# Change of mixers in a three-block forward pass: next weight tile split ahead of the last norms, second mixer's raw output weights in the residual's room, last scan in another order

## The chip, the cores and the metric

One core of one Trainium2 chip runs the whole program in one launch. The metric is the device time of one execution in microseconds (us); every kernel is run several times and the median counts.

## The reference, cut to what matters

1024 tokens of width 1024 pass through a gated delta-rule mixer (GDN, 8 heads), a gated linear-attention mixer (GLA, 4 heads) and a block of attention and feed-forward. All of it is float32. Around the change:

```python
for i in range(DEPTH):
    y = gdn_mixer(x, ...) if i == 0 else gla_mixer(x, ...)
    x = layer_norm(DEEP_ALPHA * x + y, ln_g[i], ln_b[i])
...
def gla_mixer(x, w_in, w_gk_up, b_gk, norm_w, w_out):
    p = x @ w_in
    ...
    o = gla_chunked(q, k, v, gk)
    o = gated_rmsnorm(o, norm_w, gate)
    return o @ w_out
...
h = concat([zeros, meta, x]); hn = rms_norm(h, attn_norm_g)
proj = hn @ w_in_2
```

## The kernel before, in words

The program is written as one instruction list for each engine (`pe_program` TensorE, `act_program` ScalarE, `dve_program` VectorE, `pool_program` GpSimd, `sp_program` SyncE, which issues the DMAs). Each list is in order, and waits on named events, such as `("pl", 49)`. So the order in which a list is written is the order in which that engine works, and an instruction that waits holds everything behind it on its engine.

**Precision.** Each float32 product is made of three matmuls: high part by high, low by high, high by low. So each operand is first split: ScalarE copies it into a rounded high part (`split` L1338, event `ph`; `weight_high`, `turned_high`), and VectorE or GpSimd subtracts that from the raw value to give the low part (`split` L1955 or L2823, event `pl`; `weight_low`, `turned_low`).

**Stages.** The input projections come in tiles of 128 columns, numbered u: 0 to 47 for GDN (four groups g = 0 to 3 of 12 tiles), 48 to 72 for GLA (tile 48 is the low-rank gate, then groups g = 4 and 5), 73 to 100 for the attention block. `half(u, b, hf)` (L632 to L635) multiplies tile u with one half of the tokens: 24 matmuls, 16 for tile 48. A group projects its tiles, does its chunk-local work (`decay`, `tee`, or `tees`), and then its scan: ten steps `scan_step(g, n)` or `scan_step2(g, n)`. Step n carries the state of chunk n, turns the normed output of chunk n-1 (`turn_out2`, L933), and multiplies the output of chunk n-2 with the group's output weights (`out_half`, L805 to L807: 12 matmuls for each half of the columns). The result is added to the residual row tile `y[:, n, :]` (`add_half`, L2162 and L2164).

**One step of a GLA scan.** TensorE makes the output of chunk n (L951, L954). VectorE copies it out (L2285). ScalarE sums its squares (`head_squares`, L1469). GpSimd makes the factor (`head_norm`, L2729 and L2680, event `hn`). VectorE multiplies (`head_scale`, L2134, two instructions, event `og`). TensorE turns it (L933), VectorE applies gate and weight (`gated`, L2145), ScalarE and VectorE split it (L1449, L2151). The four quarter tiles of each half of the output weights are split too: ScalarE's L1444 in steps 0 and 1, VectorE's L2156 in step 0 after `head_scale`, GpSimd's L2724 in step 1 after `head_norm`.

**The norms.** In the last group of each mixer (g = 3 and g = 5) the layer norm follows the rows as they are finished: VectorE's statistics (`layer_stats`, L2172, L2175), GpSimd's reciprocal root (`layer_rstd`, four small instructions from L2749 to L2755), ScalarE's scaling (`layer_scale`, L1462), GpSimd's gain and shift (`layer_affine`, L2759 and L2761; the last two or three rows on VectorE, L2320 and L2322). After GDN the normed rows are turned by TensorE (`norm`, L837), and split by ScalarE (L1499) and VectorE (`norm_split`, L2181) into the inputs of the next projection. After GLA a second norm stands between (`norm2`: ScalarE's L1605 and L1607, GpSimd's L2816, TensorE's L972), and then ScalarE's `spread` (L1613) and VectorE's L2331 split it (event `xbl`).

**Memory that orders the work.** The raw output weights lie in `wo`, which is the upper half of `xT`. The split parts of the projection tiles (`PW`) lie in the same place. So in the kernel before, SyncE waits for a group's last projection (tile 60 or 72) before it fetches the group's output weights (`out_weights_in`). The residual `y` is free through much of group 4 (its rows are in HBM then, and pass through three places at its start), and for a time in group 5, before `rows_back(5)` fetches them.

## Time and profile before

| | us |
|---|---|
| median of 3 runs | 3355.32 |
| lowest and highest run | 3351.07, 3356.76 |
| the profiled execution: device time | 3351.76 |
| its span, first to last instruction | 3350.0 |
| TensorE busy in the span | 3205.6 |
| mean granted TensorE clock | 0.981 |

The span runs from the first instruction that was recorded to the last; device time is 1.8 us longer. In the rows below DVE is VectorE, ACT is ScalarE, POOL is GpSimd, PE is TensorE, and L933 is line 933 of the kernel before.

### The profile page before, as it was taken

The page shows a single profiled execution, that of the slowest core. Times are in us where ns is not written, and L with a number is a line of the kernel's source. Part 1 is how long each engine was busy: PE and PEld are TensorE (multiplying, and loading weights), DVE is VectorE, ACT ScalarE, POOL GpSimd, SP SyncE. Part 2 cuts the span into 40 slices and gives each one's busy share as a digit, 9 for nine tenths or more (in the row PEclk, how much of TensorE's full clock was granted, in tenths as well). Part 3 has the DMA queues.
Part 4 walks back from the last instruction along what each step waited for, and adds up shares of the span by engine and source line. Part 5 has one row for each costly group of instructions (what it writes and reads, how often), then busy time and mean ns, then how long its engine had stood idle before and what let it go on. Part 6 is the DMA issues. An engine that isn't in the chain of part 4 may idle for free.

```text
span 3350.0 us, 48536 instructions
## 1 busy us (share of the span) xinstructions
PE 3205.6 (96%) x19989; PEld 2651.2 (79%) x19989; DVE 1698.0 (51%) x3486; ACT 1203.4 (36%) x2403; POOL 548.2 (16%) x797
## 2 busy tenths in 40 slices
PE   8999999999999989899889999899999999999998
PEld 6888888888887767787667788778888788888886
DVE  3544445354454736536653898676653343334234
ACT  4542443344344433323452132566622311111113
POOL 0230131122022513203342132000020000000000
PEclk9999999999999989999989999999999999999999
DMA  3113112211311021131112132100043311111111
GB/s 104 39 39 120 38 46 73 72 33 53 111 65 39 20 91 45 70 138 33 51 66 77 58 94 82 45 1 1 1 176 114 120 51 51 44 45 51 51 51 51
DMA packets 59479, 210.12 MB, mean 63 GB/s; under 512 B 7015, under 2 KB 11721, under 8 KB 54522
## 3 DMA queue, kind: packets, MB, share of 16 engines
q1 hardware_dynamic: 59258, 207.02, 17.7%
q8 instruction: 157, 2.57, 0.3%
q14 instruction: 64, 0.52, 0.1%
HBM read 161.91 MB, written 45.09 MB: 62 GB/s over the span
## 4 chain that ended last, share of the span: by engine, by line
PE 88%; DVE 4%; ACT 4%; POOL 2%; issue 1%; DMA 1%; SPq 0%; POOLq 0%; DVEq 0%; ACTq 0%
PE pp L632 11%; PE pp L633 11%; PE pp L635 11%; PE pp L1238 9%; PE pp L1239 9%; PE pp L1240 9%; PE pp L805 2%; PE pp L807 2%; PE pp L806 2%; PE pp L1211 2%; PE pp L1195 2%; PE pp L763 1%; PE pp L733 1%; PE pp L747 1%; PE pp L1203 1%
## 5 line engine op out<-in xcount | busy, mean ns | idle before, releaser
L632 PE MATMUL pp<-gx_hi,pw_hi 128*128 128x512 f32 x1504 | 616.0, 410 | 22.0 <-DVE pw_lo L1955 22.0
L635 PE MATMUL pp<-gx_hi,pw_lo 128*128 128x512 f32 x1504 | 593.5, 395 | 0.0
L633 PE MATMUL pp<-gx_lo,pw_hi 128*128 128x512 f32 x1504 | 593.1, 394 | 0.0
L632 PEld LDWEIGHTS pp<-gx_hi,pw_hi 128*128 128x128 f32 x1504 | 286.8, 191 | 87.4 <-DVE pw_lo L1955 22.7
L635 PEld LDWEIGHTS pp<-gx_hi,pw_lo 128*128 128x128 f32 x1504 | 286.2, 190 | 62.7
L633 PEld LDWEIGHTS pp<-gx_lo,pw_hi 128*128 128x128 f32 x1504 | 287.2, 191 | 55.1
L1238 PE MATMUL pp<-mix_hi,wt_hi 128*128 128x512 f32 x704 | 274.1, 389 | 2.8 <-DVE arena L2616 1.6
L1239 PE MATMUL pp<-mix_lo,wt_hi 128*128 128x512 f32 x704 | 273.9, 389 | 0.0
L1240 PE MATMUL pp<-mix_hi,wt_lo 128*128 128x512 f32 x672 | 261.4, 389 | 0.0
L1928 ACT ACTIVATE xT<-pp 128x1024 f32<-128x1024 f32 x22 | 22.6, 1029 | 535.3 <-PE pp L1240 535.3
L2648 DVE TENSOR_TENSOR xT<-xT,pp 128x1024 f32<-128x1024 f32 x22 | 26.9, 1221 | 368.7 <-ACT xT L1928 368.7
L1955 DVE TENSOR_TENSOR pw_lo<-arena,pw_hi 128x1024 fp32r<-128x1024 f32 x68 | 83.2, 1223 | 210.2 <-ACT pw_hi L1339 210.2
L1238 PEld LDWEIGHTS pp<-mix_hi,wt_hi 128*128 128x128 f32 x704 | 132.1, 188 | 30.5 <-DVE arena L2616 1.8
L1239 PEld LDWEIGHTS pp<-mix_lo,wt_hi 128*128 128x128 f32 x704 | 132.1, 188 | 27.4
L1240 PEld LDWEIGHTS pp<-mix_hi,wt_lo 128*128 128x128 f32 x672 | 126.1, 188 | 26.2
L2635 DVE TENSOR_TENSOR y_ffn<-y_ffn,pp 128x512 f32<-128x512 f32 x176 | 115.7, 683 | 57.4 <-PE pp L1240 56.5
L2917 POOL TENSOR_SCALAR small<-small 128x1 f32<-128x1 f32 x16 | 3.1, 192 | 821.8 <-ACT xT L1850 723.0
L1238 PE MATMUL pp<-wt_hi,a_hi 128*128 128x512 f32 x336 | 132.1, 393 | 0.0
L1239 PE MATMUL pp<-wt_lo,a_hi 128*128 128x512 f32 x336 | 131.0, 390 | 0.0
L1240 PE MATMUL pp<-wt_hi,a_lo 128*128 128x512 f32 x336 | 130.8, 389 | 0.0
L1339 ACT ACTIVATE pw_hi<-arena 128x1024 fp32r<-128x1024 f32 x68 | 71.7, 1055 | 159.4 <-PE pp L635 121.8
L2441 DVE TENSOR_SCALAR_CACHE_REDUCE xT<-y,small 128x656 bf16<-128x656 f32 (+1 forms) x124 | 128.5, 1092 | 0.0
(510 smaller groups left out, 6819.9 us busy)
## 6 DMA issues: line engine op xcount, KB each, us to landing
arena<-in_tiles_dram SPq DMA_DIRECT2D x73, 512.0 KB, 3.5
arena<-in_units_dram SPq DMA_DIRECT2D x33, 1024.0 KB, 4.8
y_scratch<-y SPq DMA_DIRECT2D x48, 512.0 KB, 2.9
y<-y_scratch SPq DMA_DIRECT2D x40, 512.0 KB, 4.4
xT<-in_tiles_dram SPq DMA_DIRECT2D x27, 512.0 KB, 4.2
xT<-in_w_outs_dram SPq DMA_DIRECT2D x12, 1024.0 KB, 7.1
arena<-gates_scratch SPq DMA_DIRECT2D x16, 512.0 KB, 3.7
xT<-in_wall_dram SPq DMA_DIRECT2D x3, 2048.0 KB, 9.7
```

The source lines that it names most:

```text
L632: mm(b[:, hs], wh[:, c], X[0][:, k, hs], k == 0, False)
L633: m = mm(b[:, hs], wh[:, c], X[1][:, k, hs], False, both and k == 7)
L635: m = mm(b[:, hs], wl[:, c], X[0][:, k, hs], False, k == 7)
L805: mm(b, hi[:, t, :], wh, t == 0, False)
L806: mm(b, hi[:, t, :], wl, False, False)
L1238: mm(o, l[0][:, c], r[0][:, d], first, False)
L1239: mm(o, l[0][:, c], r[1][:, d], False, False)
L1240: return mm(o, l[1][:, c], r[0][:, d], False, last)
L1339: act(parts(u)[0], tile_place[u], ACT.Copy).then_inc(*did("ph", u))
L1955: tt(lo, tile_place[u], hi.bitcast(F32), ALU.subtract).then_inc(*did("pl", u))
L2441: i_ = ts(vis[i], work[i], thr[:, i - 1:i] if bit < 31 else 0.0, None, ALU.is_ge, ALU.add, accum_out=count[:, i - 1:i])
L2635: tt(yv, yv, at("dn", j, n, hf), ALU.add).then_inc(*did("yd", j, n, hf))
```

## The change

It moves work at three places.

1. **From GDN to GLA.** On TensorE the five norms that ran in scan steps 4 to 8 of group 3 run in steps 5 to 9. The bank for tile 49 is taken only after the first half of tile 48 has run, and the norms get four banks where they had two. ScalarE and VectorE split tile 49 before the last layer scale, gain and shift. GpSimd does the gain and shift of row 5 in step 8, before the reciprocal root of row 6.
2. **Output weights of groups 4 and 5.** The raw weights are fetched into `y`, early (at tile 55 and at tile 64), not into `xT` after the last projection. Half of the rows that came back at tile 64 comes back when the weights have been split. The first halves of the weights are split by ScalarE at the end of the projections; on VectorE their low parts stand before `head_scale` of step 0, and on GpSimd those of the second halves in step 0, right after `head_norm`.
3. **Scan of group 5.** GpSimd's gain stands before `head_norm` and its shift after it. VectorE's `norm2` and ScalarE's `spread` move ahead in the step, VectorE's gain and shift of rows 5 and 6 behind the last statistics, and TensorE's `norm2(4)` behind the last `out_half`.

```diff
@@ out_weights
+            if g == 4:
+                return in_two(y_flat[:, 3072:7168][:, c]), in_two(wo_lo[:, c]), in_two(wo_hi[:, c])
-            return in_two(wo[:, c]), hi, in_two(wo_lo[:, c])
+            return in_two((y_flat[:, 4096:8192] if g == 5 else wo)[:, c]), hi, in_two(wo_lo[:, c])
@@ TensorE, scan_step (ScalarE and VectorE alike)
-                if g == 3 and 4 <= n < 9:
-                    norm(n - 4)
+                if g == 3 and n >= 5:
+                    norm(n - 5)
@@ TensorE, scan_step2
-                if g == 5 and n == 9:
-                    norm2(4)
                 if n >= 2:
                     for hf in range(2):
                         out_half(g, n - 2, hf, range(4))
-                if g == 5 and 5 <= n < 9:
+                if g == 5 and n >= 5:
                     norm2(n - 5)
@@ TensorE, start of group 4
-                R["n"] = Ring([2, 3, 4, 5] if g == 5 else [4, 5])
+                R["n"] = Ring([2, 3, 4, 5] if g == 5 else [4, 5, 6, 7])
-                    got = [place_(R["p"], ("proj", 48), ("low",)), place_(R["p"], ("proj", 49), ("pq", 4, 0))]
+                    got = {}
                     for hf in range(2):
-                        for u, b in zip((48, 49), got):
-                            run(half(u, b, hf))
+                        for u in (48, 49):
+                            if hf == 0:
+                                got[u] = place_(R["p"], ("proj", u), ("low",) if u == 48 else ("pq", 4, 0))
+                            run(half(u, got[u], hf))
                         if hf == 0:
                             for n in range(5, 8):
                                 norm(n)
@@ ScalarE
-                ac.wait_ge(("d", "wo", g, hf), high_free(g))
+                ac.wait_ge(("d", "wo", g, hf), ("proj", 60, 1) if g == 4 else high_free(g))
@@ values2, at its end
+                for t in range(4):
+                    weight_high(g, t, 0)
@@ scan_step2
+                if g == 5 and n >= 6:
+                    spread(n - 6)
                 if 1 <= n < 9:
                     turned_high(g, n - 1)
                 if n < 8:
                     head_squares(g, n, ob2, at("o", g, n), None)
-                if n < 2:
+                if n == 0:
                     for t in range(4):
-                        weight_high(g, t, n)
+                        weight_high(g, t, 1)
...
-                if g == 5 and n >= 6:
-                    spread(n - 6)
@@ start of group 4 (VectorE alike, with layer_affine(6))
+                    split(49, ended(4))
                     layer_scale(7, "la")
-                    split(49, ended(4))
@@ VectorE, scan_step2
+                if g == 5 and n >= 6:
+                    norm2(n - 6)
                 if n >= 2:
                     add_half(g, n - 2, 0)
-                if n < 8:
-                    head_scale(g, n, ob2)
                 if n == 0:
                     for t in range(4):
                         weight_low(g, t, 0)
+                if n < 8:
+                    head_scale(g, n, ob2)
...
-                if g == 5 and n == 9:
-                    layer_affine(5, *last_rows)
-                    layer_affine(6, *last_rows)
                 if n >= 2:
                     add_half(g, n - 2, 1)
                 if g == 5 and n >= 2:
                     layer_stats(n - 2, 5, "lb")
-                if g == 5 and n >= 6:
-                    norm2(n - 6)
+                if g == 5 and n == 9:
+                    layer_affine(5, *last_rows)
+                    layer_affine(6, *last_rows)
@@ GpSimd, scan_step
-                if g == 3 and n >= 4:
+                if g == 3 and 4 <= n < 9:
                     layer_affine(n - 4, ...)
+                if g == 3 and n == 8:
+                    layer_affine(5, ...)
@@ scan_step2
                 if g == 5 and 4 <= n < 9:
-                    layer_affine(n - 4, ...)
+                    layer_gain(n - 4, ...)
                 if n < 8:
                     head_norm(g, n)
-                if n == 1:
+                if g == 5 and 4 <= n < 9:
+                    layer_shift(n - 4, ...)
+                if n == 0:
                     for t in range(4):
                         weight_low(g, t, 1)
@@ SyncE, group 4 and 5
                     if u == 55:
                         row_in(4, 0)
                         row_in(4, 1)
+                        out_weights_in(4)
                     if u == 64:
-                        rows_back(5)
-                sp.wait_ge(("proj", 60 if g == 4 else 72, 1))
-                out_weights_in(g)
+                        rows_back(5, range(4))
+                        out_weights_in(5)
+                if g == 5:
+                    sp.wait_ge([("wol", 5, t, hf) for t, hf in some_weights])
+                    rows_back(5, range(4, 8))
```

`layer_gain` and `layer_shift` are the two halves of GpSimd's `layer_affine`, one multiplication and one addition of a 128x1024 tile.

## Rows read from the trace of the kernel before

**Rows 1.** The page, busy time of the engines.
```profile
PE 3205.6 (96%) x19989; PEld 2651.2 (79%) x19989; DVE 1698.0 (51%) x3486; ACT 1203.4 (36%) x2403; POOL 548.2 (16%) x797
```
**Rows 2.** Waits of PE: waiter, releaser, us in total, times, longest.
```profile
PE pp L933 <- DVE arena L2134: 23.9, 6, 8.8
```
**Rows 3.** Stretches: length, busy of PE, PEld, DVE, ACT, POOL, clock, DMA.
```profile
1180.00:1220.00 40.00, 34.41 (x126) 25.66 (x127) 14.37 (x19) 13.39 (x15) 0.27 (x2) 0.79 0.35 131
1376.00:1386.00 10.00, 1.16 (x8) 0.83 (x7) 7.88 (x12) 5.77 (x13) 4.15 (x5) 0.77 0.17 64
```
**Rows 4.** Timeline of PE from GDN to GLA: start, length, instruction, [idle before, releaser].
```profile
1163.94 1.09 PE L837 MATMUL pp<-consts,y 128*128 128x128 f32 x8 [2.60 <-POOL y L2761]
1171.37 0.47 PE L632 MATMUL pp<-gx_hi,pa_hi 128*128 128x512 f32 x1 [0.87 <-DVE y L2164]
1182.78 0.80 PE L632 MATMUL pp<-gx_hi,pw_hi 128*128 128x512 f32 x1 [7.52 <-DVE pw_lo L1955]
...
1196.37 0.50 PE L632 MATMUL pp<-gx_hi,pa_hi 128*128 128x512 f32 x1 [0.81 <-DVE gx_lo L2181]
```
**Rows 5.** Timeline of ACT, then DVE, then POOL in the same place.
```profile
1164.63 1.09 ACT L1499 ACTIVATE gx_hi<-pp 128x512 fp32r<-128x512 f32 x2 [3.47 <-PE pp L837]
1171.23 1.24 ACT L1462 ACTIVATE y<-y,small 128x1024 f32<-128x1024 f32 x1 [4.57 <-POOL small L2755]
1180.43 1.04 ACT L1339 ACTIVATE pw_hi<-arena 128x1024 fp32r<-128x1024 f32 x1
...
1171.26 1.29 DVE L2172 BATCH_NORM_STATS2 small<-y 128x6 f32<-128x512 f32 x2
1181.50 1.23 DVE L1955 TENSOR_TENSOR pw_lo<-arena,pw_hi 128x1024 fp32r<-128x1024 f32 x1 [3.58 <-ACT pw_hi L1339]
1193.56 1.29 DVE L2181 TENSOR_TENSOR gx_lo<-pp,gx_hi 128x512 fp32r<-128x512 f32 x2 [0.78 <-ACT gx_hi L1499]
...
1161.21 2.67 POOL L2761 TENSOR_TENSOR y<-y,arena 128x1024 f32<-128x1024 f32 x1
1169.71 0.21 POOL L2749 TENSOR_SCALAR small<-small 128x1 f32<-128x1 f32 x1 [5.83 <-DVE small L2175]
```
**Rows 6.** Timeline of the start of group 4's scan: PE, DVE, ACT, POOL.
```profile
1376.23 0.60 PE L933 MATMUL pp<-consts,arena 128*128 128x128 f32 x4
1385.67 1.11 PE L933 MATMUL pp<-consts,arena 128*128 128x128 f32 x4 [8.84 <-DVE arena L2134]
...
1374.96 0.61 DVE L2134 TENSOR_SCALAR arena<-arena,small 128x256 f32<-128x256 f32 x2 [1.48 <-POOL small L2680]
1376.86 2.50 DVE L2156 TENSOR_TENSOR wo_lo<-xT,wo_hi 128x512 fp32r<-128x512 f32 x4 [1.28 <-ACT wo_hi L1444]
1382.99 2.62 DVE L2134 TENSOR_SCALAR arena<-arena,small 128x256 f32<-128x256 f32 x2 [0.88 <-POOL small L2680]
...
1370.47 1.02 ACT L1548 ACTIVATE xT<-pp 128x1024 f32<-128x1024 f32 x1 [0.26 <-PE pp L635]
1376.19 2.19 ACT L1444 ACTIVATE wo_hi<-xT 128x512 fp32r<-128x512 f32 x4 [2.36 <-DMA xT<-in_w_outs_dram]
...
1382.93 5.04 POOL L2724 TENSOR_TENSOR wo_lo<-xT,wo_hi 128x512 fp32r<-128x512 f32 x4
```
**Rows 7.** Timeline of POOL in step 5 of group 5's scan.
```profile
1673.04 2.41 POOL L2759 TENSOR_TENSOR y<-y,arena 128x1024 f32<-128x1024 f32 x1
...
1678.61 0.73 POOL L2680 TENSOR_TENSOR small<-small,consts 128x2 f32<-128x2 f32 x1
```
**Rows 8.** Timeline of the end of group 5: PE, DVE, ACT.
```profile
1728.82 0.77 PE L632 MATMUL pp<-gx_hi,pe_hi 128*128 128x512 f32 x1 [6.06 <-DVE gx_lo L2331]
1747.73 0.50 PE L632 MATMUL pp<-gx_hi,pe_hi 128*128 128x512 f32 x1 [1.40 <-DVE gx_lo L2331]
...
1721.90 1.23 DVE L2322 TENSOR_TENSOR y<-y,arena 128x1024 f32<-128x1024 f32 x1
...
1743.30 4.25 ACT L1613 ACTIVATE gx_hi<-pp,small 128x128 fp32r<-128x128 f32 x16 [0.32 <-PE pp L972]
```

More of the change, by code:

```diff
@@ L1490, in scan_step @@
                     head_squares(g, n, ob, o1s, pj(tmp16)[:, n, :])
-                if g == 3 and 4 <= n < 9:
-                    norm(n - 4)
+                if g == 3 and n >= 5:
+                    norm(n - 5)
                 if n == 8:
@@ L2123, in scan_step @@
                     split(12 * g + 12)
-                if g == 3 and 4 <= n < 9:
-                    norm_split(n - 4)
+                if g == 3 and n >= 5:
+                    norm_split(n - 5)
                 if g == 3 and n >= 2:
@@ L2337, in dve_program @@
                 if g == 4:
+                    split(49)
                     layer_affine(6, gdn_rows, [("d", "lng"), ("d", "lnb")], "la", "yn")
-                    split(49)
                     layer_affine(7, gdn_rows, [("d", "lng"), ("d", "lnb")], "la", "yn")
@@ L2738, in scan_step @@
             def scan_step(g, n):
-                if g == 3 and n >= 4:
+                if g == 3 and 4 <= n < 9:
                     layer_affine(n - 4, gdn_rows, [("d", "lng"), ("d", "lnb")], "la", "yn")
+                if g == 3 and n == 8:
+                    layer_affine(5, gdn_rows, [("d", "lng"), ("d", "lnb")], "la", "yn")
                 if n < 8:
@@ L2757, in layer_affine, with layer_gain, layer_shift @@
             def layer_affine(n, rows, loads, name, done):
+                layer_gain(n, rows, loads, name)
+                layer_shift(n, rows, name, done)
+            def layer_gain(n, rows, loads, name):
                 po.wait_ge((name + "n", n), *loads)
                 tt(y[:, n, :], y[:, n, :], rows[0], ALU.mult).then_inc(*did(name + "m", n))
+            def layer_shift(n, rows, name, done):
                 po.wait_ge((name + "m", n))
@@ L2799, in scan_step2 @@
                 if g == 5 and 4 <= n < 9:
-                    layer_affine(n - 4, gla_rows, [("d", "ln1g"), ("d", "ln1b")], "lb", "yn2")
+                    layer_gain(n - 4, gla_rows, [("d", "ln1g"), ("d", "ln1b")], "lb")
                 if n < 8:
                     head_norm(g, n)
-                if n == 1:
+                if g == 5 and 4 <= n < 9:
+                    layer_shift(n - 4, gla_rows, "lb", "yn2")
+                if n == 0:
                     for t in range(4):
@@ L2948, in out_weights_in @@
             def out_weights_in(g):
+                raw = y_flat[:, 3072:7168] if g == 4 else y_flat[:, 4096:8192] if g == 5 else wo
                 for hf in range(2):
                     c = slice(hf * 512, hf * 512 + 512)
-                    move(wo.rearrange("p (t c) -> p t c", t=4)[:, :, c], I["w_outs"][g].rearrange("p (t c) -> p t c", t=4)[:, :, c],
+                    move(raw.rearrange("p (t c) -> p t c", t=4)[:, :, c], I["w_outs"][g].rearrange("p (t c) -> p t c", t=4)[:, :, c],
                          f"wo{hf}", "d", "wo", g, hf)
@@ L2971, in rows_through, with rows_back @@
                         row_in(g + 1, n - 6)
-            def rows_back(g):
+            def rows_back(g, some):
                 sp.wait_ge(ended(g), [("yst", g - 1, n) for n in range(8)])
-                for n in range(8):
+                for n in some:
                     move(y[:, n, :], y_dram[n], f"yr{n % 4}", "yin", g, n)
@@ L2998, in sp_program @@
                     if u == 40:
-                        rows_back(3)
+                        rows_back(3, range(8))
                 sp.wait_ge(("proj", 12 * g + 11, 1))
```

2 lines of the change are left out of this document (1 added, 1 removed).

## The prediction

> **What bounds the kernel now.** I read the page first: TensorE works 3205.6 of 3350.0 us [rows 1]. So all that any order of work can win is some 144 us of idle TensorE, plus what a low clock costs. The list of TensorE's waits, then its timeline, say where that idle time is. It stands at three places that the diff touches. From GDN to GLA there are waits of 2.60, 0.87, 7.52 and 0.81 us before the second half of tile 48 begins at 1196.37 [rows 4]. At the starts of both GLA scans `turn_out2` waits for `head_scale`, 8.84 us in group 4 [rows 6] and about as much in group 5; that pair is most of the 23.9 us in six waits [rows 2]. At the end of group 5 there are 6.06 us before tile 73 and 1.40 before its second half [rows 8]. Around the first place the granted clock averages 0.79, around the second 0.77 [rows 3]: part of the time TensorE runs at 1.2 GHz and not at 2.4. So a wait costs more than its own length. Everything between these places is a queue of matmuls without gaps, so a gain there is carried to the end.
>
> **A. From GDN to GLA.** I follow the five engines to the one point where both orders meet, the start of tile 48's second half.
>
> TensorE: the third norm stands where the fourth stood, and its row is long ready. So the 2.60 goes, and its eight transposes (1.09) start at 1163.94 - 2.60 = 1161.3. The 24 output matmuls behind them took from 1165.0 to 1170.5, 5.5 us. Then come the fourth norm's transposes, moved behind them, 1.09, and tile 48's first half at 1161.3 + 1.1 + 5.5 + 1.1 = 1169.0. It needs no wait for the last `add_half` any more (0.87), and takes 1182.78 - 7.52 - 1171.37 = 3.9: done at 1172.9 [rows 4].
>
> Tile 49's split is what it then needs. GpSimd makes gain and shift of row 5 at once behind row 4's, from 1163.9 to 1168.9 (2.41 [rows 7] and 2.67). The reciprocal root of row 6 took from 1169.71 to 1171.2; it needs VectorE's statistics too, which come earlier with the 2.60, so I take 1168.9 + 1.5 = 1170.4. ScalarE scales row 6 (1.24), copies norm 4 (1.09) and splits tile 49 (1.04): 1173.8. VectorE has in its queue the norm's split from 1172.3 (1.29), the last statistics (1.29 and 0.2), and only then tile 49's low part (1.23): 1176.3 [rows 5]. So a wait remains, 1176.3 - 1172.9 = 3.4 us for 7.52. This is what is late next.
>
> The first half of tile 49 then takes 5.5 at full clock: 1181.8. VectorE's gain and shift of rows 6 and 7, moved behind the split, are four instructions of 1.23 [rows 8] and done at 1181.2, just before TensorE asks for them. The three norms have four banks now. So VectorE's three splits, not the waits for banks, set the pace: first copy 0.55 after 0.5 of transposes, then 3 x 1.29, with the last half tile not needed at once, 1186.1. Before: 1196.37. **Gain 10.3**. The clock: half of what it costs here should go with half of the idle time, but I let the new 3.4 us pay for that and add only 0.2: 10.5. Bounds: 6, if the clock is low from 1172 on (40 matmuls, 0.2 us each more), and 14, if 3.4 us cost no clock and the statistics come sooner. SyncE's queue moves along (tile 50 waits for the last two norms, then the eight row stores).
>
> **B and C. Starts of the scans of groups 4 and 5.** The eight weight pieces wait for a DMA until 1376.19, and VectorE's low parts (2.50) then hold up `gated`. Next, `head_scale` of step 1 took 2.62 for 0.61, because GpSimd had begun its low parts 0.06 us before [rows 6]. The change takes the DMA out of it (SyncE issues it five tiles ahead of group 4's last, eight ahead of group 5's; there it displaces as many bytes of rows from the same place in the queue). It puts the other two against step 0 instead. Step by step in group 4: ScalarE's four high parts (2.19) follow its copy that ends at 1371.5, so `head_squares` starts 0.75 late, and `hn` comes at 1374.96 + 0.75 = 1375.7. VectorE does its low parts from 1373.5 to 1376.0. GpSimd begins its low parts at 1375.7, right behind `hn`, and so `head_scale` of step 0, at 1376.0, is blocked as it was in step 1: 1378.3. The row turns at 1378.4, not at 1376.23. `gated` follows at 1379.0, not behind VectorE's low parts at 1379.3. From there to `head_scale` took 3.7: 1382.7, now without GpSimd (1375.7 + 5.04 = 1380.7), 0.61. `turn_out2` of step 1 at 1383.4, not at 1385.67. **Gain 2.3**, and 0.6 for a shorter low clock: 2.9 each. Most of the 8.84 us was never the DMA. Bounds: 0 (GpSimd's small `hn` is slowed too) and 5.5 (no blocking, no low clock).
>
> Behind it, SyncE now waits for the last low part, some 10 us into group 5's scan (1380.7 - 1370.5), before it fetches rows 4 to 7, the norm's gain and shift and tile 73. They are asked for from step 4 on; I cost that at nothing, covered by steps 1 to 3, and at 5 us or so if it isn't.
>
> **D. Scan of group 5 and its end.** GpSimd's 2.41 and 2.67 stood before `hn` in each step from 4. Now only the gain does. But the shift starts at the end of `hn`, at the time when VectorE gets `head_scale`, and that pair blocks [rows 6]. From the start T of the gain, at 1673.04, `hn` ended at 1679.34, T + 6.3 [rows 7], and `head_scale` 0.6 later, T + 6.9. Without the shift `hn` ends at T + 3.6; the shift then runs until T + 6.2, and `head_scale` ends at T + 6.6, about 0.4 after it. So the steps gain 0.3 each, some 0.8 in all. At the end TensorE no longer waits for row 4's norm before the last `out_half`, and VectorE's low parts for tile 73 come before the four 1.23s [rows 8]. So tile 73 starts some 10 us sooner. But it only runs into the next wait. The second half of tile 73 needs the last low parts, and these hang on a chain of ScalarE (L1605, L1607, splits, `spread`, ending with 4.25 us for the last two rows), which starts with row 5's gain and shift on VectorE. These stand behind the last statistics now: 1722.1 by the same steps, for 1723.1 [rows 8]. **Gain 1.8** of the 10, counting one us of waits inside the chain. Bounds: -3 (the chain later by the two pieces of 1.29 ahead of it) and 9 (no blocking in four steps).
>
> **Sum.** 10.5 + 2.9 + 2.9 + 1.8 = 18.1. The profiled execution took 3351.8, so 3333.7. It lies 3.6 below the median of the runs, 3355.3; on the median's basis the forecast is 3337.2.
>
> **A rule weighed.** The rows have GpSimd starting 0.06 us before VectorE, and VectorE at four times its length [rows 6]. The Trainium skill (SBUF — State Buffer, "Who interferes with whom") says that of two such instructions the one that starts first holds the shared ports for its whole length, and that the order decides who blocks. By that rule VectorE could also come first, and GpSimd's shift would wait 0.6 for it; that is the first rival below, which works from the rows alone.
>
> **Rivals.**
> *Larger: `head_scale` gets in before the shift.* Then steps 4 to 8 lose their waits, the rest of the 23.9 us after the two long ones, 23.9 - 17.6 = 6.3 [rows 2], B and C gain 1.0 more each, the chain at the end follows by another 1: 18.1 + 6.3 + 2 + 1 = 27, 3328. Against it: in the one pair that the trace shows, GpSimd won.
> *No change: the clock takes it back.* Idle time in more and shorter pieces, with transposes between, could keep the clock low as long as before. Then A gives 6, B and C give 0, D loses 1: 3350. For it: 0.79 and 0.77 now [rows 3]; against it: the sum of the waits falls by more than half.
> *Slower: the last scan becomes serial.* If from step 4 to 9 `spread` (2.15 per row, half of 4.25 [rows 8]) and VectorE's `norm2` (2.1), moved ahead, are waited for in each step, and the shift in full (2.67), a step is longer by up to 6.9; six steps, 41 us, from which TensorE's own work of the steps hides a third: 27. With A, B and C: 3355.3 - 16.3 + 27 = 3366. It decides once a step takes over 14 us. Against it: `norm2` fits into the time in which `head_scale` is blocked anyway.
>
> **How the numbers follow.** Forecast 3337 (own range 3331 to 3343), chance 0.62. Larger gain 0.17, no change 0.16, slower 0.05. A measurement of this kernel tells 0.2% (6.7 us) from no change. All of the first two cases are faster, and a quarter of the third: 0.83. The rest of the third is the same, 0.12. The range reaches from the larger case's middle less its own 2 us to the third's upper part: 3326 to 3348; some 0.15 lies outside.
>
> **What would show it.** Right: tile 49 waits 3 to 4 us, not 7.5, and tile 48's second half starts 10 us sooner counted from the last GDN matmul; `head_scale` of step 0 of groups 4 and 5 takes over 2 us, that of step 1 0.6; in steps 4 to 7 it starts with the shift and takes over 2 us; tile 73 starts 8 to 12 us sooner, its second half only 1 to 3 (beyond the gains ahead of it). Wrong: a `head_scale` of 0.6 beside a shift, a clock under 0.8 from GDN to GLA, or steps of over 12 us in the last scan.

## The result and the profile after

| | before | after |
|---|---|---|
| median of the runs, us | 3355.89 (4 runs) | 3337.64 (4 runs, 3333.65 to 3340.6) |
| the profiled execution, us | 3351.76 | 3333.65 |
| its span, us | 3350.0 | 3331.9 |
| mean granted TensorE clock | 0.981 | 0.983 |

The ratio is 0.9948, 95% interval 0.9931 to 0.9965. The change is faster by 18.3 us, and the forecast was 3337.

Line numbers have moved by 2 to 14: L935 is what L933 was, L2138 is L2134 (`head_scale`), L634 is L632, L972 is `norm2` in both. The kernels of the experiments have line numbers of their own, a few lines off. The page of the changed kernel, busy time, beside [rows 1]:

```profile
PE 3199.8 (96%) x19989; PEld 2649.1 (80%) x19989; DVE 1699.8 (51%) x3486; ACT 1201.2 (36%) x2403; POOL 548.3 (16%) x797
```

TensorE has the same 19989 instructions and works 5.8 us less on them: that part of the 18.1 us is a low clock that lasts shorter. The other 12.3 are idle time. The list of TensorE's waits (us in all, times, longest), beside [rows 2]:

```profile
PE pp L935 <- DVE arena L2138: 17.2, 7, 4.4
...
PE pp L972 <- DVE gx_lo L2335: 2.6, 2, 2.3
PE pp L972 <- ACT arena L1611: 2.4, 1, 2.4
```

The two waits of nearly 9 us are two of 4.4 and two of 2.1 to 2.2 now. At the end of group 5 the 6.06 us ahead of tile 73 [rows 8] are gone from the list, and shorter waits stand there: 2.6 and 2.4 before the transposes of rows 5 to 7 (L972). The stretches of [rows 3], taken 11 us sooner (length, busy of PE, PEld, DVE, ACT, POOL, clock, DMA):

```profile
1169.00:1209.00 40.00, 34.34 (x138) 26.00 (x137) 20.02 (x28) 15.54 (x18) 5.54 (x9) 0.87 0.38 139
1365.00:1375.00 10.00, 3.38 (x15) 2.47 (x14) 6.96 (x12) 2.20 (x8) 6.07 (x6) 0.76 0.00 0
```

From GDN to GLA the clock averages 0.87 for 0.79. At the start of group 4's scan it is as low as before (0.76 for 0.77) while TensorE waits, but for less time (6.8 us from 1370.1, for 10.2 from 1381.3).

**From GDN to GLA.** Timeline of PE, then ACT, DVE and POOL, beside [rows 4, 5]:

```profile
1176.00 0.77 PE L634 MATMUL pp<-gx_hi,pw_hi 128*128 128x512 f32 x1 [4.16 <-DVE pw_lo L1959]
1187.33 0.50 PE L634 MATMUL pp<-gx_hi,pa_hi 128*128 128x512 f32 x1 [1.14 <-DVE gx_lo L2185]
...
1172.38 1.05 ACT L1341 ACTIVATE pw_hi<-arena 128x1024 fp32r<-128x1024 f32 x1
...
1163.52 2.52 DVE L1957 TENSOR_TENSOR pa_hi<-arena,pa_hi 128x128 fp32r<-128x128 f32 x1 [1.64 <-ACT pa_hi L1341]
1172.03 1.29 DVE L2185 TENSOR_TENSOR gx_lo<-pp,gx_hi 128x512 fp32r<-128x512 f32 x2 [2.20 <-ACT gx_hi L1501]
1173.24 1.28 DVE L2176 BATCH_NORM_STATS2 small<-y 128x6 f32<-128x512 f32 x2
1174.67 1.18 DVE L1959 TENSOR_TENSOR pw_lo<-arena,pw_hi 128x1024 fp32r<-128x1024 f32 x1
...
1163.50 2.39 POOL L2769 TENSOR_TENSOR y<-y,arena 128x1024 f32<-128x1024 f32 x1
1174.85 1.08 POOL L2755 TENSOR_SCALAR small<-small 128x1 f32<-128x1 f32 x1 [4.60 <-DVE small L2179]
```

The 2.60 and 0.87 us are gone, the 7.52 is 4.16, and the second half of tile 48 starts 9.0 us sooner. Tile 49's low part stands in VectorE's queue behind a norm's split and the last statistics, as the forecast had it. Not foreseen: the low part of tile 48 (L1957) took 2.52 us; GpSimd's new gain of row 5 had begun 0.02 us before it. When the same kernel was run again (`changed_again` below), VectorE was 0.03 us ahead there:

```profile
1162.77 0.29 DVE L1957 TENSOR_TENSOR pa_hi<-arena,pa_hi 128x128 fp32r<-128x128 f32 x1 [1.59 <-ACT pa_hi L1341]
...
1162.80 2.52 POOL L2769 TENSOR_TENSOR y<-y,arena 128x1024 f32<-128x1024 f32 x1
```

So which of the two starts first decides the 2.2 us, and it falls either way in one and the same program. Of the ten profiled kernels with part A, GpSimd is first in six (2.52 or 2.53 us for the low part) and VectorE in four (0.29 or 0.30). TensorE loses nothing by it: eight of the ten are alike up to group 4's scan, and their way there (column A of the table below) takes 210.6 to 212.3 us in the one case and 210.6 to 212.0 in the other.

**Start of group 4's scan.** Timeline of PE, DVE, ACT and POOL, beside [rows 6]:

```profile
1367.67 0.66 PE L935 MATMUL pp<-consts,arena 128*128 128x128 f32 x4 [2.18 <-DVE arena L2138]
1372.77 1.11 PE L935 MATMUL pp<-consts,arena 128*128 128x128 f32 x4 [4.44 <-DVE arena L2138]
...
1362.48 2.49 DVE L2160 TENSOR_TENSOR wo_hi<-y,wo_lo 128x512 fp32r<-128x512 f32 x4
1364.99 2.63 DVE L2138 TENSOR_SCALAR arena<-arena,small 128x256 f32<-128x256 f32 x2
1372.09 0.62 DVE L2138 TENSOR_SCALAR arena<-arena,small 128x256 f32<-128x256 f32 x2 [0.87 <-POOL small L2684]
...
1363.35 2.18 ACT L1446 ACTIVATE wo_lo<-y 128x512 fp32r<-128x512 f32 x4
...
1364.93 5.03 POOL L2728 TENSOR_TENSOR wo_hi<-y,wo_lo 128x512 fp32r<-128x512 f32 x4
```

The blocked `head_scale` (2.63 us) is that of step 0 now, GpSimd again 0.06 us ahead of it, and that of step 1 takes 0.62.

**Group 5's scan from step 4.** Timeline of DVE, then POOL:

```profile
1649.41 2.71 DVE L2138 TENSOR_SCALAR arena<-arena,small 128x256 f32<-128x256 f32 x2 [0.30 <-POOL small L2684]
1672.14 1.05 DVE L2138 TENSOR_SCALAR arena<-arena,small 128x256 f32<-128x256 f32 x2
...
1649.35 2.35 POOL L2773 TENSOR_TENSOR y<-y,arena 128x1024 f32<-128x1024 f32 x1
1670.38 2.39 POOL L2773 TENSOR_TENSOR y<-y,arena 128x1024 f32<-128x1024 f32 x1
```

In step 4 the shift began 0.06 us ahead of `head_scale`, which took 2.71 us (2.36 in step 5). In steps 6 and 7 `norm2` stands ahead of it on VectorE and takes up most of the shift's time; it took 1.05 and 1.02.

**End of group 5.** Timeline of PE, DVE and ACT, beside [rows 8]:

```profile
1701.02 0.47 PE L634 MATMUL pp<-gx_hi,pe_hi 128*128 128x512 f32 x1 [1.62 <-DVE y L2168]
1709.16 1.09 PE L972 MATMUL pp<-consts,arena 128*128 128x128 f32 x8 [2.43 <-ACT arena L1611]
1728.17 0.80 PE L634 MATMUL pp<-gx_hi,pe_hi 128*128 128x512 f32 x1 [1.04 <-DVE gx_lo L2335]
...
1702.40 1.18 DVE L2324 TENSOR_TENSOR y<-y,arena 128x1024 f32<-128x1024 f32 x1
...
1704.87 1.06 ACT L1609 ACTIVATE arena<-y 128x1024 f32<-128x1024 f32 x1 [5.18 <-DVE y L2326]
```

Tile 73 starts 27.8 us sooner, 16.8 of them from the parts ahead of it; its second half starts 19.6 sooner, 2.7 beyond those 16.8.

### The profile page after: what moved, and what is told of

Read it like the earlier page. It is cut to its first block, busy times and chain, and to the rows that moved or that the text cites. A ratio compares the mean times of both kernels' runs of the same rounds, so it can differ in the third digit from the quotient of the medians.

```text
span 3331.9 us, 48532 instructions
## 1 busy us (share of the span) xinstructions
PE 3199.8 (96%) x19989; PEld 2649.1 (80%) x19989; DVE 1699.8 (51%) x3486; ACT 1201.2 (36%) x2403; POOL 548.3 (16%) x797
## 4 chain that ended last, share of the span: by engine, by line
PE 87%; ACT 4%; DVE 4%; POOL 1%; issue 1%; DMA 1%; SPq 0%; POOLq 0%; DVEq 0%; ACTq 0%
PE pp L634 11%; PE pp L635 11%; PE pp L637 10%; PE pp L1240 9%; PE pp L1242 9%; PE pp L1241 9%; PE pp L807 2%; PE pp L809 2%; PE pp L808 2%; PE pp L1213 2%; PE pp L1197 2%; PE pp L765 1%; PE pp L735 1%; PE pp L749 1%; PE pp L747 1%
## 5 line engine op out<-in xcount | busy, mean ns | idle before, releaser
L634 PE MATMUL pp<-gx_hi,pw_hi 128*128 128x512 f32 x1504 | 615.3, 409 | 18.8 <-DVE pw_lo L1959 18.8
L634 PEld LDWEIGHTS pp<-gx_hi,pw_hi 128*128 128x128 f32 x1504 | 286.6, 191 | 84.2 <-DVE pw_lo L1959 19.6
L1240 PE MATMUL pp<-wt_hi,a_hi 128*128 128x512 f32 x336 | 132.1, 393 | 0.0
```

The source lines that it names most:

```text
L634: mm(b[:, hs], wh[:, c], X[0][:, k, hs], k == 0, False)
L1240: mm(o, l[0][:, c], r[0][:, d], first, False)
```

## The experiments

Absolute times of one profiled run differ by some us from the next even where the instructions are the same, so each part is read by intervals between two starts in the timeline of PE. A step's transposes, or its `turn_out2`, are here those that turn the output of that step's chunk. **A**: from the transposes of step 6 of the last GDN scan to the second half of tile 48, and on to the first matmul of group 4's scan. **B, C**: from a scan's first matmul to `turn_out2` of step 1 and of step 3. **D**: from `turn_out2` of step 3 of group 5 to the first half of tile 73, to its second half, and to the first index score.

| kernel | A: 48's 2nd half, scan | B: step 1, 3 | C: step 1, 3 | D: 73, 2nd half, score |
|---|---|---|---|---|
| before | 47.3, 221.2 | 15.4, 35.4 | 15.3, 35.0 | 70.4, 89.3, 133.6 |
| after | 38.6, 210.6 | 13.4, 32.5 | 13.4, 32.0 | 59.4, 86.6, 132.7 |
| after, run again | 39.7, 212.0 | 13.8, 33.3 | 13.4, 32.1 | 59.5, 86.6, 132.8 |
| A alone | 39.4, 211.9 | 15.6, 35.5 | 15.6, 35.1 | 70.4, 89.2, 133.5 |
| B and C alone | 47.4, 218.2 | 13.4, 32.5 | 13.4, 32.0 | 69.3, 88.1, 132.4 |
| D alone | 48.0, 221.8 | 15.5, 35.4 | 15.2, 34.9 | 59.0, 86.2, 132.3 |
| weights early, old order | 47.3, 218.2 | 14.0, 32.8 | 14.0, 33.9 | 70.5, 89.4, 135.4 |
| low parts cut in two | 39.6, 212.0 | 11.4, 30.1 | 11.4, 30.9 | 59.0, 86.1, 132.3 |
| low parts wait | 39.8, 210.6 | 13.5, 32.2 | 13.5, 32.8 | 59.0, 86.1, 132.6 |
| shift waits | 39.9, 210.7 | 13.4, 32.2 | 13.4, 32.7 | 63.5, 90.7, 136.9 |
| row 5 early | 39.9, 212.3 | 13.9, 33.3 | 13.4, 32.1 | 59.5, 82.4, 128.8 |
| tile 49 early | 34.2, 206.5 | 13.9, 33.2 | 13.4, 32.0 | 59.5, 86.6, 132.7 |
| row 4's norm back | 39.8, 210.6 | 13.4, 32.3 | 13.4, 32.7 | 62.5, 89.7, 136.1 |
| three edits together | 33.0, 205.3 | 11.4, 30.0 | 11.4, 30.0 | 59.5, 82.3, 128.7 |

A column repeats within 0.5 us where only waits decide (step 1 of a scan; tile 73's start in the new order), and within 1 to 4 us where a low clock lies in it: of the four kernels without A, two take 221 to 222 us to the scan and two 218, with the same instructions of TensorE. The low clock lasted 17.0 us in all between 1160 and 1230 in the kernel before and 10.2 in the one with B and C alone. The two of 218 are those that fetch the weights early, but that is not the reason: of the 3.0 us between the kernel before and B and C alone, 2.9 are there when group 4's first chunk sum begins (`sums`, 1247.8 and 1245.7), and the early weights are asked for only at 1266.6.

One gain of A lies ahead of its first mark. The first norm no longer stands in step 4, so the way from the transposes of step 3 to those of step 4 is shorter. PE in the kernel before, then in the changed one:

```profile
1114.29 0.60 PE L794 MATMUL pp<-consts,arena 128*128 128x128 f32 x4
1119.44 1.03 PE L837 MATMUL pp<-consts,y 128*128 128x128 f32 x8
1125.88 0.60 PE L794 MATMUL pp<-consts,arena 128*128 128x128 f32 x4
...
1115.04 0.60 PE L796 MATMUL pp<-consts,arena 128*128 128x128 f32 x4
1125.52 0.60 PE L796 MATMUL pp<-consts,arena 128*128 128x128 f32 x4
```

It takes 10.5 us in all ten kernels with A and 11.6 in the four without. Column A holds one norm more with A than without, so A is worth 1.1 us more than its column shows.

A second measure keeps the clock apart. TensorE has 19989 instructions in each of these kernels, so its idle time (the span less its busy time on the page) shows the waits alone, and what its busy time gains or loses is the clock. Idle are 144.4 us before, 137.4 with A alone, 140.5 with B and C, 143.1 with D; 132.1 after and 130.7 in the run again; 118.5 with the three edits.

### Each part alone

The kernel before with one part of the diff each. Of A, B and C, and D one line that stands for the rest (the hunks are those of the diff above):

```
 # A (TensorE; with it ScalarE, VectorE, GpSimd from GDN to GLA)
-                if g == 3 and 4 <= n < 9:
-                    norm(n - 4)
+                if g == 3 and n >= 5:
+                    norm(n - 5)
 # B, C (SyncE; with it raw weights in y, order of steps 0 and 1)
                         row_in(4, 1)
+                        out_weights_in(4)
 # D (GpSimd; with it spread, norm2, gains and shifts of group 5)
-                    layer_affine(n - 4, gla_rows, ..., "lb", "yn2")
+                    layer_gain(n - 4, gla_rows, ..., "lb")
```

> The kernel before with only the changes from GDN to GLA (part A). My theory, that A is a matter of its own: the first matmul of group 4's scan starts 10.9 us sooner than in the kernel before (1370.3 there), as in the full change; no further gain and no loss behind it, so the first matmul of group 5's scan and the first index score also come 10.9 sooner (0.5 either way), time 3345. Rival, that the low clock takes part of it back: 6 at group 4's scan, or a gain that shrinks to under 9 by the first index score.

Measured: 3341.47 us, ratio 0.9969 (0.9959 to 0.998), 10.4 us by the ratio. Group 4's scan starts 10.3 us sooner and the first index score comes 10.1 sooner, where 10.9 was expected. Intervals B, C and D are those of before within 0.3. The stretch A takes 211.9 us, 9.3 and 9.9 less than in two of the kernels without A and 6.3 less than in the other two. So A is a matter of its own, and nothing of it is lost behind it: my theory, but with a size that hangs on the clock: TensorE idles 7.0 us less, and the other 3.1 of the profiled run's 10.1 are the clock. Which of A's moves makes how much of it was not tried.

> The kernel before with only the early raw weights and the new order of steps 0 and 1 in the scans of groups 4 and 5 (parts B and C). My theory: the first matmul of group 4's scan at the same time as before, that of group 5's scan 2.9 us sooner, turn_out2 of step 2 of group 5 5.8 sooner, and 5.8 at the end: time 3350. Rival, that the wait was the transfer's: the 8.84 us of turn_out2 of step 1 goes nearly whole, 6 or more for each group, 3343.

Measured: 3343.52 us, ratio 0.9967 (0.9954 to 0.9979), 11.1 us by the ratio. The two scans gain 2.8 and 3.0, as I said, 5.8 in all, and the wait of step 1 stays at 4.4 in both. The rival, that each wait of nearly 9 us goes whole, falls. Yet the time fell to the rival's 3343, not to my 3350. Of the profiled run's 9.2 us, 3.9 are idle time, which is what step 1 of the two scans gains (2.0 and 1.9); the other 5.3 are the same instructions at a higher clock. Some of that is at the two scans; 2.9 lie in stretch A ahead of the early loads, so B and C did not make them, and 1.2 in D. The medians differ by the clock too: the kernel before took 3353.4 to 3357.7 us in its runs at a mean granted clock of 0.979 and 3344.6 at 0.984, and the runs of B and C have 0.982 to 0.986. At 0.983 two of them took 3341.5 and 3342.6, and four of before 3345.3 to 3348.5. So 11.1 is too large for B and C. Whether they raise the clock anywhere but at the scans stays open.

> The kernel before with only the new order of group 5's scan from step 4 on (part D: gain and shift apart, spread and norm2 moved, row 4's norm behind the last out_half). My theory: counted from turn_out2 of step 2 of group 5, the first half of tile 73 starts 9 to 11 us sooner, its second half 2 to 3 sooner, the first index score 1 to 2 sooner: time 3354. Rival 1, that a step was made longer or the low clock takes it all: the first index score not sooner, or later by up to 3. Rival 2, that the steps' waits were the cost: the first index score 6 sooner.

Measured: 3351.20 us, ratio 0.9994 (0.9985 to 1.0003), 2.0 us by the ratio, which the interval does not tell from none. The first half of tile 73 comes 11.4 us sooner (9 to 11 expected), its second half 3.1 (2 to 3), the first index score 1.3 (1 to 2). So my theory holds, 0.1 and 0.4 us past two of its bounds, and both rivals fall. Between the second half of tile 73 and the first score, 1.8 us are given back (46.1 us for 44.3). TensorE is idle for 0.5 us of it in both kernels; the clock averages 0.91 for 0.95 in the kernel before. All ten kernels with D take 46.1 to 46.5 us for this stretch, three of the four without it 44.2 to 44.3, and the fourth (weights early, old order) 46.1.

> The kernel before with the raw weights of groups 4 and 5 in the residual's rooms and fetched early, but the steps of both scans in the old order. My theory, that most of the 8.84 us was never the transfer: head_scale of step 1 still starts beside GpSimd's low parts and takes over 2 us, turn_out2 of step 1 comes only 1.0 to 1.5 us sooner in each group, 2 to 3 us in all: 3353. Rival, the transfer was the wait: turn_out2 of step 1 comes 4 us or more sooner in each group, as much as or more than with the new order.

```
 # kernel before, with the early loads of B and C, but
 # weight_high, weight_low and head_scale in their old places
+                        out_weights_in(4)
```

Measured: 3346.15 us, ratio 0.9984 (0.9975 to 0.9992), 5.4 us by the ratio; the profiled run, 3352.34, is the slowest of the ten. Timeline of PE, DVE and POOL in group 4, step 1:

```profile
1382.59 1.12 PE L935 MATMUL pp<-consts,arena 128*128 128x128 f32 x4 [7.46 <-DVE arena L2136]
...
1379.92 2.62 DVE L2136 TENSOR_SCALAR arena<-arena,small 128x256 f32<-128x256 f32 x2 [0.88 <-POOL small L2682]
...
1379.85 5.03 POOL L2726 TENSOR_TENSOR wo_hi<-y,wo_lo 128x512 fp32r<-128x512 f32 x4
```

With the transfer out of the way the wait is still 7.46 us, and step 1 comes 1.4 and 1.3 sooner: most of the 8.84 was not the transfer. But up to step 3 group 4 gains 2.5 of the 2.8, since the low clock there lasts 6.8 us for 10.2; group 5, where it stays 10.2, gains 1.2. So a wait shorter by 1.4 us can bring another 1.2 through the clock, or not.

### What the blocked `head_scale` costs

```
 # GpSimd, scan_step2 of the changed kernel, low parts cut in two
-                if n == 0:
-                    for t in range(4):
+                if n < 2:
+                    po.wait_ge(("og", g, n))
+                    for t in range(2 * n, 2 * n + 2):
                         weight_low(g, t, 1)
```

> The changed kernel, with GpSimd's four low parts of the weights cut in two: two behind head_scale of step 0 (it waits for it) and two behind head_scale of step 1. My theory, that in the changed kernel the pair in step 0 is what the scans' starts still lose: head_scale of step 0 takes 0.6 us for 2.63, and turn_out2 of step 1 starts 2.0 us sooner after the first matmul of the scan, 11.4 for 13.4, in both groups; the transpose of step 2 likewise 2.0 sooner. Rival, that the loss is elsewhere (GpSimd's work itself, or ScalarE's high parts): 13.4 stays within 0.5.

Measured: 3327.36 us in one run, beside 3357.10 for the kernel before. Timeline of DVE and POOL, steps 0 and 1 of group 4:

```profile
1364.91 0.61 DVE L2138 TENSOR_SCALAR arena<-arena,small 128x256 f32<-128x256 f32 x2
1370.01 0.61 DVE L2138 TENSOR_SCALAR arena<-arena,small 128x256 f32<-128x256 f32 x2 [0.87 <-POOL small L2684]
...
1365.61 2.50 POOL L2728 TENSOR_TENSOR wo_hi<-y,wo_lo 128x512 fp32r<-128x512 f32 x2 [0.73 <-DVE arena L2138]
```

`head_scale` takes 0.61 in both steps, and step 1 comes 2.0 us sooner in both groups: 11.4 for 13.4, as expected. Step 2 comes 2.4 and 1.1 sooner, where 2.0 was expected in both.

```
 # GpSimd, the same place, all four low parts wait
                 if n == 0:
+                    po.wait_ge(("og", g, 0))
                     for t in range(4):
```

> The changed kernel, with GpSimd waiting for head_scale of step 0 before all four of its low parts, 5.03 us in one piece. This takes the blocking away and leaves GpSimd's work where it is. My theory, that GpSimd's own queue is the next limit: head_scale of step 0 takes 0.6, but the reciprocal root of step 1 stands behind the low parts, so turn_out2 of step 1 stays within 0.5 of the changed kernel's 13.4 after the first matmul of the scan. Rival, that the blocking alone was the cost (the larger rival of the prediction, 1.0 or more for each group): 12.4 or less.

Measured: 3333.84 us in one run; step 1 at 13.5 in both groups. Timeline of PE, then POOL:

```profile
1363.18 0.66 PE L935 MATMUL pp<-consts,arena 128*128 128x128 f32 x4 [0.17 <-DVE arena L2138]
1370.36 1.12 PE L935 MATMUL pp<-consts,arena 128*128 128x128 f32 x4 [6.52 <-DVE arena L2138]
...
1363.21 5.38 POOL L2728 TENSOR_TENSOR wo_hi<-y,wo_lo 128x512 fp32r<-128x512 f32 x4 [0.73 <-DVE arena L2138]
1368.67 0.19 POOL L2733 TENSOR_SCALAR small<-small 128x2 f32<-128x2 f32 x1
```

Step 0 gains its 2 us (0.17 for 2.18) and step 1 loses them (6.52 for 4.44): the root of step 1 (L2733) now starts as the low parts end. Without the blocking GpSimd's own 5 us are the limit. Taking the blocking away pays only if GpSimd's piece is cut too.

```
 # GpSimd, scan_step2 of the changed kernel, shift
+                    if n < 8:
+                        po.wait_ge(("og", g, n))
                     layer_shift(n - 4, gla_rows, "lb", "yn2")
```

> The changed kernel, with GpSimd waiting for head_scale before the shift in steps 4 to 7 of group 5's scan, so that head_scale comes first. This makes the larger rival of the prediction true by force. The rival: the rest of the steps' waits goes, TensorE's 2.00, 0.46 and 1.55 us before the transposes of steps 4, 6 and 7 fall to under 0.3, tile 73's first half starts 4 us sooner (counted from the transpose of step 3) and its second half and the end follow by 4. My theory: head_scale takes 0.6, step 4 gains its 2.00, but in steps 6 and 7 the shift starts 2.5 us later, behind VectorE's norm2, and the chain on ScalarE with it: the first half of tile 73 0 to 2 sooner, its second half not sooner, or later by up to 2.5.

Measured: 3336.21 us in one run. Timeline of PE, DVE and POOL, step 6:

```profile
1671.16 0.63 PE L935 MATMUL pp<-consts,arena 128*128 128x128 f32 x4 [2.66 <-DVE arena L2138]
...
1667.74 2.15 DVE L2335 SCALAR_TENSOR_TENSOR gx_lo<-pp,small,gx_hi 128x128 fp32r<-128x128 f32 x8
1670.41 0.61 DVE L2138 TENSOR_SCALAR arena<-arena,small 128x256 f32<-128x256 f32 x2
...
1671.09 2.36 POOL L2773 TENSOR_TENSOR y<-y,arena 128x1024 f32<-128x1024 f32 x1 [2.10 <-DVE arena L2138]
```

`head_scale` takes 0.61 in every step, step 4 comes without a wait, and yet both halves of tile 73 and the score come 4.0 to 4.1 us later. GpSimd stands idle for 2.1 us ahead of the shift in steps 6 and 7, the steps from 5 to 6 and 6 to 7 take 12.2 us for 10.0 and 10.3, and TensorE's waits in steps 5 to 7 grow to 0.99, 2.66 and 3.52. So with the larger rival's order made by force, the scan as a whole gets slower. It does not fall everywhere: in steps 4 and 5, where the shift waits 0.73 us, the rival's gain is there (19.2 us for 21.8 from step 3 to step 5). Steps 6 and 7, where VectorE's `norm2` stands ahead of `head_scale`, lose 4.2, and what is behind them another 2.4. To hold GpSimd back in steps 4 and 5 alone was not tried. My theory named the place (steps 6 and 7) and not the size: it had the first half 0 to 2 sooner and the second at most 2.5 later.

### The end of group 5

```
 # TensorE, scan_step2 of the changed kernel, row 4's norm as before
+                if g == 5 and n == 9:
+                    norm2(4)
                 if n >= 2:
                     for hf in range(2):
                         out_half(g, n - 2, hf, range(4))
-                if g == 5 and n >= 5:
+                if g == 5 and 5 <= n < 9:
                     norm2(n - 5)
```

> The changed kernel, with row 4's norm on TensorE ahead of the last out_half again, as it was before. My theory, that the sooner start of tile 73 is hidden by the chain behind it: its first half starts 8 to 10 us later than in the changed kernel (59.4 us after the transpose of step 3 there), its second half within 1.0 of the changed kernel's 86.6. Rival, that this edit made the gain of part D: the second half 2 us later or more.

Measured: 3341.88 us in one run. My theory falls on both counts: the first half comes 3.1 us later (not 8 to 10), the second half 3.1 and the score 3.4. The rival holds. Timeline of PE, then DVE:

```profile
1699.49 1.97 PE L974 MATMUL pp<-consts,arena 128*128 128x128 f32 x8 [4.91 <-ACT arena L1613]
...
1709.86 1.18 DVE L2326 TENSOR_TENSOR y<-y,arena 128x1024 f32<-128x1024 f32 x1
```

TensorE waits 4.91 us for row 4's norm before the last `out_half`, so the last row comes later, its statistics too, and behind them VectorE's gain of row 5, on which the chain hangs: 1709.86 here is 63.9 us after step 3, for 60.8 in the changed kernel. So with the rest of the new order, this one move is worth 3.4 us, and without it D would be a loss of 2.5 against the kernel before (136.1 for 133.6), in these single profiles. The other 7.9 us of the sooner start of tile 73 (70.4 to 62.5) come from the rest of the new order; which piece of it was not tried.

```
 # VectorE, scan_step2 of the changed kernel, gain and shift of row 5
+                if g == 5 and n == 9:
+                    layer_affine(5, *last_rows)
                 if g == 5 and n >= 6:
                     norm2(n - 6)
                 ...
                 if g == 5 and n == 9:
-                    layer_affine(5, *last_rows)
                     layer_affine(6, *last_rows)
```

> The changed kernel, with VectorE's gain and shift of row 5 at the head of step 9 of group 5's scan (it was idle for 2.69 us there) and not behind the last statistics. My theory, that the chain from row 5's gain and shift over ScalarE sets the end of this stretch: the Square of row 5 on ScalarE comes 5 us sooner, behind row 6's scaling; the 2.43 us wait of row 5's transposes shrinks; the second half of tile 73 and the first index score come 4 to 5 us sooner, counted from the transpose of step 3. Rival, that another chain (row 7's statistics, or tile 73's split) sets it: 1 us sooner or less.

Measured: 3330.94 us in one run. The second half of tile 73 comes 4.2 us sooner, the score 4.0. Timeline of ACT, then PE:

```profile
1700.20 1.09 ACT L1609 ACTIVATE arena<-y 128x1024 f32<-128x1024 f32 x1
...
1708.90 0.50 PE L634 MATMUL pp<-gx_hi,pe_hi 128*128 128x512 f32 x1 [0.66 <-POOL pe_lo L2838]
```

Row 5's Square stands at 58.1 us after step 3 for 63.3, the wait for row 5's transposes is gone, and that before the rest of tile 73's first half is 0.66 for 2.28. So the chain that starts with row 5 does set the end of this stretch. What is late next is VectorE's low part of the last rows: 4.98 us before the last transposes.

### The wait that was left from GDN to GLA

```
 # ScalarE and VectorE, scan_step of the changed kernel; the calls of
 # split(49) behind the scan go
+                if g == 3 and n == 9:
+                    split(49, ended(4))          # ScalarE
                 if g == 3 and n >= 3:
                     layer_scale(n - 3, "la")
...
+                if g == 3 and n == 9:
+                    split(49)                    # VectorE
+                    layer_stats(7, 3, "la")
                 if g == 3 and n >= 5:
                     norm_split(n - 5)
```

> The changed kernel, with tile 49's split ahead of row 6's scaling on ScalarE and, on VectorE, behind the last addition, ahead of the last statistics and of norm 4's split. My theory, that the wait of 4.16 us before tile 49 is VectorE's queue: it falls to under 0.6, and the second half of tile 48 starts 3.0 to 3.5 us sooner, 35.3 for 38.6 us after the transposes of step 6 of the last GDN scan. Rival, that row 7's chain (statistics, root, scaling, gain and shift) is as late: a wait of 2 us or more appears before row 7's transposes, and the second half of tile 48 comes 1 us sooner or less.

Measured: 3326.00 us in one run. Timeline of PE:

```profile
1168.01 0.47 PE L634 MATMUL pp<-gx_hi,pw_hi 128*128 128x512 f32 x1 [0.56 <-DVE pw_lo L1960]
1176.21 1.16 PE L839 MATMUL pp<-consts,y 128*128 128x128 f32 x8 [0.72 <-DVE gx_lo L2189]
1178.51 0.50 PE L634 MATMUL pp<-gx_hi,pa_hi 128*128 128x512 f32 x1 [1.14 <-DVE gx_lo L2189]
```

The 4.16 us are 0.56, and the second half of tile 48 comes at 34.2, 4.4 sooner than in the changed kernel's first profile and 5.5 sooner than in the run again. That is more than the wait: no low clock lies between 1130 and 1191.8 in this run, where the changed kernel's began at 1175.6. The rival, row 7's chain, falls: 0.72 us before the third norm.

### The three edits together

> The changed kernel with three of the edits tried: the low parts cut in two, tile 49's split early, and row 5's gain and shift at the head of step 9. If the three gains are each a stretch of their own, as I think, they add: 2.4 and 1.1 to 2.4 at the two scans, 4.4 to 5.7 from GDN to GLA, 4.2 at the end of group 5, together 12 to 15 us less than the changed kernel, about 3324, a ratio of 0.991 to the kernel before. Rival, that the low clock or a common limit takes one of them back: under 8 us.

> The changed kernel itself, beside the kernel before and the three edits together, so that the sum of its parts can be set against it. My theory, that the parts add: a ratio of 0.993 to 0.996. Rival, that the parts hinder one another: over 0.997.

Measured side by side: the changed kernel 3338.16 us, ratio 0.9962 (0.9948 to 0.9976); the three edits together 3322.79, ratio 0.9914 (0.9899 to 0.9929). The three edits add: 15.4 us below the changed kernel by the medians (12 to 15 expected), and the table has each gain in its own column. This version beats both kernels.

The changed kernel's ratio, 0.9962, lies just past the 0.993 to 0.996 that I gave and short of the rival's 0.997. Its two ratios, 0.9948 and 0.9962, are a gain of 17.4 and 12.7 us. The parts alone, by their ratios, add up to 10.4 + 11.1 + 2.0 = 23.5. By their intervals they add up to some 16: A 9.6 (8.5 in its column, the mean of the four kernels without it, 219.8, less the mean of the eight with it and with no further edit in that stretch, 211.3; and the 1.1 ahead of the first mark), B and C 5.8, D 1. The whole change lies around the 16. By TensorE's idle time the parts add up closely: 7.0 + 3.9 + 1.3 = 12.2 us, and the whole change has 12.3 and 13.7 in its two profiles. So they do not hinder one another in their waits. The 23.5 holds besides what the clock gave the runs of B and C alone.

## Why the prediction was right

The forecast (3337, 3337.64 measured) and its sum for the profiled execution (3333.7, 3333.65 measured) were met to the us, and the terms nearly so: A 10.9 for 10.5, B 2.9 and C 3.0 for 2.9 each, D 0.85 for 1.8, and 0.4 in the long rest of the span. That closeness is partly luck, as the later runs show.

**A.** The steps came as worked out. The root of row 6 was done at 1170.2 (1170.4), tile 49's split on ScalarE at 1173.4 (1173.8), its low part on VectorE at 1175.9 (1176.3). TensorE was ready sooner, at 1171.8 (1172.9), so the wait is 4.16 for 3.4. The second half of tile 48 came at 1187.3, not 1186.1: "the last half tile not needed at once" was wrong, it waited 1.14 for just that. On the other side I gave the clock 0.2 us, and up to the gate's matmuls (1196.6 for 1207.3) it gave 1.6. My account also leaves out the 1.1 us that TensorE has gained by step 4 already. Over all the profiled runs A is 9.6 with it, not 10.9: the profile of after drew a short low clock (3.4 us from 1175.6, where the run again has 6.8). So the term was about 1 too large, inside its bounds of 6 and 14, and closer than its working deserved.

**B and C.** Right in mechanism and size. The blocked pair moved from step 1 to step 0, `head_scale` took 2.63 and 0.62, and step 1 came 2.0 us sooner by the waits (2.3 said) and 2.9 by step 3 with the clock. The run with the weights early confirms that the transfer was not most of the 8.84; the run with the parts cut in two, that the blocked pair still cost 2.0 of what remained. The Trainium skill (SBUF — State Buffer, "Who interferes with whom") says that the order of issue decides who blocks, for the whole instruction. These runs agree, in both orders: 2.63 us for `head_scale` with GpSimd 0.06 us ahead, and 0.29 for tile 48's low part with VectorE 0.03 us ahead, where it took 2.52 behind GpSimd. The cost I set at nothing was nothing: rows 4 to 7 were fetched from 1620.2, 10.6 us into group 5's scan, and no engine's wait in that scan is put down to a DMA.

**D.** The four steps became 1.0 us shorter (0.8 said), and the end was as forecast: 11.0 us sooner for tile 73's start (8 to 12), 2.7 for its second half (1 to 3). The term came out at 0.85 for 1.8, and three points of its working failed. The pair of shift and `head_scale` formed in steps 4 and 5 (2.71 and 2.36 us) but not in 6 and 7, where `norm2` stood between (1.05 and 1.02, over 2 said). The last 1.9 us went to a low clock between tile 73's second half and the first score, which I had not priced there. And of tile 73's sooner start I said that "it only runs into the next wait", without naming what the sooner last `out_half` does besides: it brings forward the last statistics, and with them row 5's gain and shift, where the chain starts. My 1722.1 needs that: behind the statistics as they were (done at 1727.7) gain and shift would end at 1730.1. The run with row 4's norm back shows 3.4 us for it. I had the shift of row 5 end 1.0 us sooner; from step 3 on, it ended 1.5 sooner.

**The rivals.** *Larger* was made true by force in the last scan, and cost 4 us instead of gaining 6.3 (2.6 gained in steps 4 and 5, the rest lost behind them); at the start of a scan it gives nothing by itself (13.5 for 13.4). *No change* fell with A and with B and C alone, both faster by 0.3%. But the clock does decide: it moves the stretch of A by 1.7 us among the kernels with A and by 3.6 among those without, and most of what D gains is gone with it. *Slower* did not come: steps of 10.0 to 11.1 us. Its mechanism is real, though, as the waiting shift shows, whose steps took 12.2.

## What to carry to other kernels

When two engines block each other, moving the pair to another step moves the loss; it goes only when the first engine waits for the second and its own work is cut so that nothing behind it is late. Ask of each wait what starts late because of it, not only how long it is: a move on TensorE that seemed to run into the next wait fed the chain that made that wait. A gain of a few us in one profiled execution has to be read by intervals between near starts, and over more than one profile, before it is called the size of a part. Idle time and busy time set apart say more than medians: here the idle times of the parts add up to that of the whole, and the medians do not.

## What was not expected

GpSimd's small instructions are slowed by VectorE as well: in the timeline from GDN to GLA the first one of row 7's root took 1.08 us beside tile 49's low part on VectorE, where that of row 6 took 0.21; with tile 49 early, where the low part stands elsewhere, row 7's took 0.21 as well. And a low part of 128x128, 0.29 us in the kernel before, took 2.52 beside a GpSimd instruction of 2.39: what an order costs does not go by the size of the blocked instruction, and the order itself can differ from one execution of a program to the next.
